# A decoder layer on eight cores: opening's last tiles and bias moved up, divisions one a slot, squares on ScalarE, sums behind copies, row loads spread in the output projection

## The diff under test

In the opening's list, the pieces of row tiles 10 and 11 (`sq`, `sc`, `tr`), the loads `cs` and the store `bw` move ahead, and the copies of transposed tiles 9 to 11 go from VectorE to ScalarE. The softmax division `fin` becomes four pieces in four slots. The squares `sqy` of the convolution's output go from GpSimd to ScalarE, in two halves, and the sums `s1` and `s2` stand behind the next copies `cv`. `sc` joins the pieces that a head's copy goes ahead of. The first MLP item's relu is taken in parts between the last norms. The row loads 12 to 15 of the output projection each wait for the residual add of the tile nine before. A one-column activation stands at the start of ScalarE's program.

```diff
-            ("kw", 2), ("ka", 0), ("ka", 1), job_half(1, 1, "Q", 0), job_half(0, 1, "Q", 1), job_half(1, 1, "Q", 1),
-            job_half(0, 1, "Q", 2), ("km", 0), ("cw", 3, 1), job_half(1, 1, "Q", 2), ("oh",), ("qr", 0), job_half(0, 1, "Q", 3),
-            job_half(1, 1, "Q", 3), ("cw", 4, 0), ("tr", 9), ("gate", 0), ("mx", 0, 0), ("bw", 0), ("hw", 0), ("hw", 1), ("br", 0),
-            job_half(0, 1, "g", 0), ("mx", 0, 1), ("cw", 4, 1), job_half(1, 1, "g", 0), ("cs", 2), ("mx", 0, 2), job_half(0, 1, "a", 0),
-            ("sq", 10), ("mx", 0, 3), ("ldx", 12), ("sel", 0), job_half(1, 1, "a", 0), ("hw", 2), ("von", 0),
-            job_half(0, 1, "g", 1), ("ldx", 13), job_half(1, 1, "g", 1), job_half(0, 1, "a", 1), ("bt", 0), job_half(1, 1, "a", 1),
-            job_half(0, 1, "g", 2), job_half(1, 1, "g", 2), ("sq", 11), ("sc", 10), ("sc", 11), job_half(0, 1, "a", 2),
-            job_half(1, 1, "a", 2), job_half(0, 1, "g", 3), job_half(1, 1, "g", 3), ("tr", 10), job_half(0, 1, "a", 3), ("tr", 11),
+            ("kw", 2), ("ka", 0), ("ka", 1), ("cs", 2), job_half(1, 1, "Q", 0), job_half(0, 1, "Q", 1), job_half(1, 1, "Q", 1),
+            job_half(0, 1, "Q", 2), ("km", 0), ("cw", 3, 1), job_half(1, 1, "Q", 2), ("oh",), ("bw", 0), ("qr", 0), job_half(0, 1, "Q", 3),
+            job_half(1, 1, "Q", 3), ("cw", 4, 0), ("tr", 9), ("gate", 0), ("mx", 0, 0), ("sq", 10), ("hw", 0), ("hw", 1), ("br", 0),
+            job_half(0, 1, "g", 0), ("mx", 0, 1), ("cw", 4, 1), job_half(1, 1, "g", 0), ("mx", 0, 2), job_half(0, 1, "a", 0),
+            ("sq", 11), ("mx", 0, 3), ("ldx", 12), ("sel", 0), ("sc", 10), job_half(1, 1, "a", 0), ("hw", 2), ("von", 0),
+            job_half(0, 1, "g", 1), ("ldx", 13), job_half(1, 1, "g", 1), job_half(0, 1, "a", 1), ("bt", 0), ("sc", 11), job_half(1, 1, "a", 1),
+            ("tr", 10), job_half(0, 1, "g", 2), job_half(1, 1, "g", 2), job_half(0, 1, "a", 2),
+            job_half(1, 1, "a", 2), ("tr", 11), job_half(0, 1, "g", 3), job_half(1, 1, "g", 3), job_half(0, 1, "a", 3),
...
-            for kind, k in zip(("den", "rec", "rw", "bc", "fin") if m < 7 else ("den",), lag):
+            for kind, k in zip(("den", "rec", "rw", "bc") if m < 7 else ("den",), lag):
                 slots[e + k][1].insert(0, (kind, m))
+            for q in range(4 if m < 7 else 0):
+                slots[e + lag[4] + q][1].insert(0, ("fin", m, q))
...
-                at(s_[2] + 1, ("s1", u // 4), ("sqy", u // 4))
-                at(s_[2] + 6, ("s2", u // 4))
+                at(s_[2] + 1, ("sqy", u // 4, 0))
+                at(s_[2] + 2, ("sqy", u // 4, 1))
+                at(14 + (3 * u + 5) * 40 // 48 + 1 if u < 15 else s_[2] + 1, ("s1", u // 4))
+                at(14 + (3 * u + 11) * 40 // 48 + 1 if u < 15 else s_[2] + 4, ("s2", u // 4))
...
-        at(120, ("h1", 10), ("h1", 11), ("h1", 12), ("h1", 13))
+        at(120, ("h1", 10), ("h1", 11))
...
             if kind == "tr":
-                return "a" if item[1] < 8 and item[1] % 2 == 0 else "v"
+                return "a" if item[1] < 8 and item[1] % 2 == 0 or 9 <= item[1] < 12 else "v"
...
         # ScalarE
+                elif kind == "sqy":
+                    ct, half = item[1:]
+                    cols = slice(1024 * half, 1024 * half + 1024)
+                    wait_read(act, ("cv", 4 * ct + 3))
+                    if ct >= 1:
+                        act.wait_ge(v_s2.h, ct)
+                    a_sqy.on(act.activation(out=sq[:, cols], in_=yv[:, ct].rearrange("p b c -> p (b c)")[:, cols], func=AF.Square))
...
+            act.wait_ge(d_ident.h, 16)
+            act.activation(out=warm[:], in_=ident[:, 0:1], func=AF.Square)
...
             for i in range(16):
+                if i == 13:
+                    up_act(0, [0])
                 if i + 2 < 16:
                     rms_act(i + 2, i + 2)
+                if i == 13:
+                    up_act(0, [1])
+                turn_hn(i)
                 if i == 14:
-                    up_act(0)
-                turn_hn(i)
+                    up_act(0, [2, 3])
...
         # VectorE
-                    dve.wait_ge(p_sqy.h, ct + 1)
+                    dve.wait_ge(a_sqy.h, 2 * ct + 2)
...
-                    if head and (item[0] in ("km", "mx", "sel", "s1", "s2", "ls", "ln", "co", "bd") or item[0] == "job" and JOBS[item[1]][1] == "a"):
+                    if head and (item[0] in ("sc", "km", "mx", "sel", "s1", "s2", "ls", "ln", "co", "bd") or item[0] == "job" and JOBS[item[1]][1] == "a"):
...
             for i in range(16):
                 if i + 2 < 16:
                     add_op(i + 2)
+                if i == 14:
+                    up_dve(0, [0, 1])
                 if i + 1 < 16:
                     scale_hn(i + 1)
...
                 if i == 14:
-                    up_dve(0)
+                    up_dve(0, [2, 3])
...
         # GpSimd
                 elif kind == "fin":
-                    m = item[1]
+                    m, q = item[1:]
+                    n = 4 * m + q
...
-                    pool.wait_ge(v_un.h, 4 * m + 4)
+                    pool.wait_ge(v_un.h, n + 1)
...
-                elif kind == "sqy":
-                    ct = item[1]
-                    own_done(p_sqy)
-                    wait_read(pool, ("cv", 4 * ct + 3))
-                    if ct >= 1:
-                        pool.wait_ge(v_s2.h, ct)
-                    yb = yv[:, ct].rearrange("p b c -> p (b c)")
-                    p_sqy.on(pool.tensor_tensor(out=sq, in0=yb, in1=yb, op=ALU.mult))
...
         # SyncE
             write_rc(7)
             spread_rc(7)
-            for i in range(14, 16):
+            for i in range(12, 16):
+                sp.wait_ge(v_h1.h, i - 8)
                 load_h1(i)
```

More of the change, by code:

```diff
@@ L95, in build_program @@
         mhalf1 = sb("mhalf1", [128, 1])
+        warm = sb("warm", [128, 1])
         st4 = sb("st4", [128, 3, 4])
@@ L279, in build_program @@
         d_cvc, v_bz, p_bd, v_bd, v_hc, t_cv = sem("d_cvc"), sem("v_bz"), sem("p_bd"), sem("v_bd"), sem("v_hc"), sem("t_cv")
-        p_sqy, v_s1, v_s2, t_mom = sem("p_sqy"), sem("v_s1"), sem("v_s2"), sem("t_mom")
+        a_sqy, v_s1, v_s2, t_mom = sem("a_sqy"), sem("v_s1"), sem("v_s2"), sem("t_mom")
         v_lnm, p_lnr, v_ln, a_th, v_cv = sem("v_lnm"), sem("p_lnr"), sem("v_ln"), sem("a_th"), sem("v_cv")
@@ L1329, in piece @@
                 elif kind == "fin":
-                    m = item[1]
+                    m, q = item[1:]
+                    n = 4 * m + q
+                    c, h = divmod(n, NH)
+                    r0 = 64 * (h % 2)
                     own_done(p_fin)
                     pool.wait_ge(d_bc.h, 32 * (m + 1))
-                    pool.wait_ge(v_un.h, 4 * m + 4)
+                    pool.wait_ge(v_un.h, n + 1)
                     if m == 0:
@@ L1336, in piece @@
                         pool.wait_ge(v_wc.h, 20)
[L1337 to L1341, removed]
+                    p_fin.on(pool.tensor_tensor(out=MX[r0:r0 + 64, h // 2, 512 * c:512 * (c + 1)], in0=un[r0:r0 + 64, un_slot(n), :],
+                                                in1=rbc[r0:r0 + 64, q // 2, :], op=ALU.mult))
                 elif kind == "bd":
```

## What the kernel has to compute

```python
def reference(x, ...):                      # x: (4, 4096, 1024) float32
    xn = rms_norm(x, g_mix_norm)
    q, k, v, u = split(xn @ w_in)           # 512 + 512 + 512 + 1024 columns
    attn = moba_attention(rope(q), rope(k), v)   # own block causal, plus the top 3 of the past blocks of 256
    conv = conformer_conv(u, ...)           # GLU, causal depthwise conv(31), layer_norm, swish
    h = x + concat([attn, conv]) @ w_out
    hn = rms_norm(h, g_mlp_norm)
    h = h + square(relu(hn @ w_mlp_in)) @ w_mlp_out      # 4096 wide
    return rms_norm(h, g_final)
```

## The kernel as it stood

| | |
|---|---|
| time, median | 1104.71 us (lowest 1100.92) |
| profiled execution, its own time | 1102.57 us |
| its span, slowest core (core 6) | 1100.9 us (the cores: 1084.4 to 1100.9) |
| TensorE busy | 1024.8 us, 93% |
| VectorE busy | 624.7 us, 57% |
| ScalarE busy | 520.3 us, 47% |
| GpSimd busy | 159.9 us, 15% |
| mean granted TensorE clock, core 6 | 0.986 |

### Profiler output for the unedited kernel

One profiled execution on the slowest core, in us unless ns is written; L12 is line 12 of the kernel. 1 busy time (PEld: TensorE's weight loads), 2 busy tenths in 40 slices (PEclk: granted clock), 3 DMA queues, 4 the chain that ended last, 5 costly groups with the idle time before them and its releaser, 6 DMA issues.

```text
span 1100.9 us, 17497 instructions; the slowest of 8 cores (1084.4 to 1100.9 us)
## 1 busy us (share of the span) xinstructions
PE 1024.8 (93%) x5260; PEld 495.0 (45%) x5362; DVE 624.7 (57%) x969; ACT 520.3 (47%) x693; POOL 159.9 (15%) x193
## 2 busy tenths in 40 slices
PE   4988989999999999989888989999999999999995
PEld 2444545454444454754333434444444444444442
DVE  2785355444442345886944646565656565656587
ACT  5534356576766768657982432222222222222143
POOL 1111033011300202743421200000000000000023
PEclk9999999999999999999999999999999999999998
DMA  8968244243412216413388653121212121312034
GB/s 281 313 203 260 65 133 126 77 117 91 125 49 55 67 30 167 119 46 117 101 277 168 166 131 107 48 101 53 97 57 97 57 96 58 93 62 77 1 126 180
DMA packets 74985, 126.41 MB, mean 115 GB/s; under 512 B 24048, under 2 KB 41072, under 8 KB 74352
## 3 DMA queue, kind: packets, MB, share of 16 engines
q1 hardware_dynamic: 57712, 121.05, 35.7%
q10 hardware_dynamic: 17184, 4.25, 2.5%
HBM read 103.65 MB, written 17.37 MB: 110 GB/s over the span
## 4 chain that ended last, share of the span: by engine, by line
PE 76%; DMA 6%; issue 5%; DVE 5%; ACT 3%; SPq 2%; POOL 2%; ACTq 0%; DVEq 0%; POOLq 0%
PE ps_JB L743 19%; PE ps_SA L762 18%; PE ps_SA L584 10%; PE ps_JB L645 9%; PE ps_OB L607 7%; PE ps_JB L640 3%; PE ps_SA L726 3%; DMA sb_BIG<-sb_BIG 2%; ACT sb_BIG L851 2%; PE ps_JB L607 2%; DMA sb_BIG<-w_in 1%; DMA q_scratch<-sb_BIG 1%; DVE sb_BIG L1284 1%; PE ps_SA L640 1%; PE ps_TB L618 1%
## 5 line engine op out<-in xcount | busy, mean ns | idle before, releaser
L851 ACT ACTIVATE sb_BIG<-ps_SA 128x1024 bf16<-128x1024 f32 (+1 forms) x288 | 278.9, 998 | 89.3 <-PE ps_SA L584 66.3
L743 PE MATMUL ps_JB<-sb_BIG 128*128 128x512 bf16 x1002 | 227.2, 381 | 4.9 <-ACT sb_BIG L896 3.8
L762 PE MATMUL ps_SA<-sb_BIG 128*128 128x512 bf16 x1005 | 226.3, 379 | 4.6 <-DVE sb_BIG L1284 1.8
L896 ACT ACTIVATE sb_BIG<-ps_JB 128x512 f32<-128x512 f32 x128 | 76.0, 596 | 296.0 <-PE ps_JB L743 291.8
L1284 DVE TENSOR_TENSOR sb_BIG<-ps_SA,sb_BIG 128x1024 f32<-128x1024 f32 x128 | 156.6, 1224 | 53.6 <-PE ps_SA L762 53.4
L584 PE MATMUL ps_SA<-sb_BIG 80*128 80x512 bf16 (+3 forms) x640 | 175.3, 355 | 11.7 <-ACT sb_BIG L851 9.5
L743 PEld LDWEIGHTS ps_JB<-sb_BIG 128*128 128x128 bf16 x1024 | 100.4, 98 | 126.4 <-issue 7.1
L762 PEld LDWEIGHTS ps_SA<-sb_BIG 128*128 128x128 bf16 x1024 | 96.7, 98 | 128.9 <-issue 23.4
L1234 DVE TENSOR_TENSOR sb_BIG<-sb_BIG 128x512 bf16<-128x512 f32 x128 | 88.3, 691 | 115.8 <-ACT sb_BIG L896 115.7
L645 PE MATMUL ps_JB<-sb_BIG 128*128 128x512 bf16 x526 | 132.1, 382 | 7.1 <-DVE sb_BIG L1148 3.2
L607 PE MATMUL ps_OB<-sb_BIG 128*128 128x512 bf16 (+3 forms) x493 | 129.1, 349 | 6.5 <-DVE sb_BIG L1186 5.0
(11 more groups left out here) (132 smaller groups left out, 965.7 us busy)
## 6 DMA issues: line engine op xcount, KB each, us to landing
sb_BIG<-w_m SPq DMA_DIRECT2D x32, 1024.0 KB, 6.1
sb_BIG<-x_loc SPq DMA_DIRECT2D x48, 512.0 KB, 6.3
sb_BIG<-w_in SPq DMA_DIRECT2D x10, 1024.0 KB, 13.3
y<-sb_BIG SPq DMA_DIRECT2D x15, 512.0 KB, 2.6
sb_BIG<-r_scratch SPq DMA_DIRECT2D x16, 256.0 KB, 4.2
sb_BIG<-k_scratch SPq DMA_DIRECT2D x8, 512.0 KB, 5.6
sb_BIG<-wtap SPq DMA_DIRECT2D x8, 512.0 KB, 4.6
sb_BIG<-w_out SPq DMA_DIRECT2D x8, 512.0 KB, 5.6
```

Of the source, the lines that this page charges most:

```text
L743: ins = pe.matmul(JB[ft % 2][:], lhsT=W1B[fb % 2][:, k, ft * 128:(ft + 1) * 128], rhs=HN[:, k, 512 * tc:512 * (tc + 1)], start=(k == 0), s ...
L762: ins = pe.matmul(SA[ti % 2][:, half * 512:(half + 1) * 512], lhsT=FF[:, ii % 2, ft, 128 * ti:128 * (ti + 1)], rhs=W2B[:, fb % 2, ft, half ...
L851: a_exp.on(act.activation(out=PTb[:, wi % 3, 0:w], in_=SA[wi % 2][:, 0:w], func=AF.Exp, scale=0.125))
L896: a_rl.on(act.activation(out=rl[:, ft % 2, :], in_=JB[ft % 2][:], func=AF.Relu))
```

## Forecast, written ahead of the run

TensorE, busy 1024.8 of 1100.9 us, was taken as the bound. Waits of 15.3 us plus 7 us for the clock made 22 us, counted at about 65%, some 14 us; the forecast was 1089 us, range 1078 to 1101.

## On the chip

The kernel now needs 1.4% less time.

The changed kernel takes 1085.88 us (median; 1085.44 to 1087.94) against 1102.82 us for the kernel before: a ratio of 0.9864, with a 95% interval of 0.9824 to 0.9903. That is 1.4% faster, beyond the interval and short of 2%. One of the four executions of the kernel before, at 1188.86 us, ran in a slower state of the chip, and the ratio and every later time leave such executions out: the kernel before then stands at 1100.92 us, 15.0 us above the changed one.

The account below looks back on a forecast made before the run.

Parts of the forecast that it names:

- about 65% of 22 us: Whole kernel: share of the waits and clock loss counted as gain, some 14 us, because waits move and squares are new work.
- The main cause: the convolution: Convolution: TensorE's 4.8 us wait for VectorE's bias add goes, with squares on ScalarE and sums no longer ahead of it.
- The opening, 3.0 us: End of the opening: a projection's 3.0 us wait for a transposed tile's copy goes, as tiles 10 and 11 come earlier.
- The output projection, 4.7 us: Output projection: TensorE's 4.7 us wait for the residual add goes, as row loads ahead of a 6.97 us transposing DMA are spaced.
- The MLP's start, 2.8 us: MLP's start: one 2.8 us wait for ScalarE's relu goes, the relu now standing between the last norms.
- The clock, 7 us as an estimate: Four wait places: work lost at lower granted clock, 3.4 us in the 4.7 us stall's stretch, 7 us taken for all.
- The divisions: Softmax divisions, placed one a slot: claimed to be worth next to nothing.
- The early activation: Activation at the start of ScalarE's program: claimed to be worth next to nothing.
- The strongest way to the other side: A ScalarE square awaits a late VectorE add, delaying exponentials; row loads still meet transposes: about 1110 us; over 2% slower, chance 0.03.

## Looking back

### Why the prediction was right, and where its parts were not

The prediction said 1089 us in a range of 1078 to 1101, and most likely within 2%. Measured were 1085.88 us, a gain of 15.0 us over the 1100.92 us of the kernel before, where the prediction counted 15.7 from the 1104.71 us it started from. Its own sum does not give that: about 65% of 22 us is 14 us, which leads to 1091 us and not to 1089. Direction and size hold as a whole; its terms do not all, and that they add up so well is partly luck, for one was worth nothing, others were too large and 3.1 us came from where nothing was expected. Point by point:

**The main cause: the convolution, 4.8 us.** The prediction read a TensorE wait of 4.8 us for VectorE's bias add as removable. It was the right term: the stretch fell from 77.7 to 72.9 us in the mean, on every core, the largest single part of the 10.8 us that the mean core gained. That the 4.8 us of the wait came back as 4.8 us is partly chance. The squares on ScalarE brought a new wait of 1.7 us for exponentials, so TensorE's idle time there fell only from 5.4 to 2.2 us in the mean; the rest is the granted clock, which stood at 1.2 GHz for a while on every core before (0.96 of full speed over the stretch, in the mean) and on three of eight after (0.99). It named two reasons as if they added, the squares off GpSimd and the sums behind the bias adds. The runs show that either is enough. With the squares put back alone the stretch took 72.3 us, with the sums put back alone 72.6, with both put back 78.3, and with the squares alone moved in the kernel before 72.9. In time the convolution is a little under half of the gain: the squares alone took 6.7 us off the kernel before, and the change without the squares' and the sums' move still took 8.2 us off. The mechanism is a queue on VectorE: three scalings that take 6 us beside GpSimd's square instead of 2.8 without it, then a sum of 2.3 us, then the bias add that frees a PSUM bank. With only the slow scalings there, TensorE waits 1.3 us for the bias add, with only the sum not at all; with both it waits 4.8 us.

Why the scaling is slow is in the kernel before: the square ran from 466.48 to 470.21 us, one scaling began at 466.79 and ended at 470.76, 0.55 us behind the square's end, where scalings alone take 0.69. The Trainium skill (SBUF — State Buffer, section "Who interferes with whom") has VectorE, in its two-port modes, which such a scaling can enter, share one pair of ports with GpSimd; the one that comes first holds it to its instruction's end while the other blocks. The trace agrees, with these numbers. The same section says that a reduction on VectorE never contends; the trace agrees: the sums took 2.27 to 2.29 us with and without GpSimd at work beside them.

**The opening, 3.0 us: this step failed.** The prediction counted the wait for a transposed tile's copy as gone. It went, but TensorE then waited 1.7 to 3.9 us for a weight cast instead (the copy had cost 1.7 to 3.1), the granted clock between 60 and 80 us fell to 0.83 to 0.91 on five of eight cores, where it had been 1.00 on all, and the opening took 85.7 us in the mean against 85.5. The square of row tile 10, moved ahead, waits on ScalarE for its row to arrive and holds up the cast behind it, as the timeline of the kernel after, core 6, shows:

```profile
65.26 1.06 ACT L801 ACTIVATE sb_BIG<-sb_BIG 128x1024 bf16<-128x1024 f32 x1 [2.25 <-DMA sb_BIG<-x_loc]
...
66.31 1.32 ACT L812 ACTIVATE sb_BIG<-sb_BIG,sb_vecs 128x512 bf16<-128x512 f32 x2
...
67.78 2.45 PE L651 MATMUL ps_SA<-sb_BIG 128*128 128x512 bf16 x8 [3.16 <-ACT sb_BIG L812]
```

With the old order put back into the changed kernel the wait for the copy returned (4.9 us on the slowest core), and the time was 1086.12 us, among the 1086.04 to 1087.06 us of three kernels with the new order on the same chip. The prediction checked what the moved pieces released, and not what their new place held up.

**The output projection, 4.7 us: too large for the mean core, and the reason holds only in part.** The prediction blamed row loads that delay a transposing DMA. On the slowest cores the stage fell from 62.6 to 56.8 us, but in the mean only from 57.7 to 55.9: the 4.7 us were read from the one core where they were largest. Spreading the loads alone in the kernel before gave 56.3 us in the mean and no gain in time that can be measured (a ratio of 0.9985, 0.9964 to 1.0006); putting them back into the changed kernel gave 56.2, and with the relu put back too 55.7. The loads do have a part: in seven kernels with them spread the third transposing DMA took at most 2.8 us on any core, in the kernel before up to 6.97, and 5.63 with the squares alone moved there. But in the two kernels with the loads put back into the change it took at most 4.10 and 2.67, and the stage stays short; what else in the change shortens it is open. How long the transposes take differs from core to core in one execution, 1.25 us for most and 6.97 us for one on the slowest core before.

**The MLP's start, 2.8 us: right mechanism, too large.** The longest wait for the relu fell from 2.8 to 0.5 us on the slowest core; with relu and row loads put back it was 1.4 us there, and the MLP was 1.2 us longer in the mean than with the row loads put back alone. Over all kernels run, the MLP took 459.5 us in the mean with the relu between the norms and 460.8 without. So the term is worth about 1 us.

**The clock, 7 us as an estimate.** Core 6 of before ran at a mean granted clock of 0.986 over 1100.9 us, core 5 of after at 0.990 over 1084.5: 15.4 and 10.8 us of clock not granted, 4.6 us less; in the mean of the cores it was 9.3 and 7.5, 1.8 us less. The 7 us were too large. In the output projection of before TensorE stood idle for the 4.7 us up to 604.9 us, and the granted clock was 0.50, that is 1.2 GHz, from 604.9 to 610.3 us, which costs about 2.7 us; the stretch, at 0.83 before, is at 1.00 after. In the mean more came back in the convolution (above), and some was lost in the opening. The Trainium skill (TensorE: Matmul & The Clock Gate, section "Part 1: The HAM clock gate") names 1.2 and 2.4 GHz as the two states and idleness as what lowers the clock; the trace agrees, with 0.50 of the full clock right behind the stall and 1.00 in the stretch without it.

**Not foreseen: the chunks ahead of the convolution, 3.1 us in the mean.** Chunks 0 to 2, the attention ahead of the convolution, became 1.6, 0.7 and 0.8 us shorter. The divisions, called worth next to nothing, are: with them put back in one piece, chunk 1 took 105.5 us instead of 105.1, but chunk 2 took 141.8 instead of 142.2 and the convolution stretch 72.0 instead of 72.9, so splitting them won nothing there. The opening's old order left both chunks at 105.1 and 142.2 us. What is left for chunk 2 and most likely for chunk 1 is the one word `sc` (the scaling of a row tile) in the list of pieces that a head's copy goes ahead of on VectorE, since TensorE's wait for those copies fell on all cores, from 3.2 to 3.8 us to 2.0 to 2.3; this was argued by elimination, not run alone. Chunk 0 differed by more than its gain between runs (78.5 to 80.2 us with the opening and the divisions of the change; 80.1 with the squares alone in the kernel before), and its 1.6 us stay open. The early activation, also called worth next to nothing, was not run alone.

**The strongest way to the other side** did not come: a square on ScalarE could have waited for a late bias add and held back the exponentials. TensorE's waits for exponentials in that stretch are two, 1.7 us together, where the kernel before had none, so the risk was real and small.

### What to carry to other kernels

When two parts of a change remove the same wait, undoing each alone shows nothing; undo them together, or add one alone to the kernel before, before calling either worthless. Read a wait on all cores before it goes into a sum: where every core had it (4.8 us here) the stage got shorter on every core; where it was largest on the slowest core (4.7 us there, none to 3.4 on the others) the mean core won 1.8 us. When a long instruction goes to another engine, count what waits there behind it (1.7 us here). And when a piece moves ahead in an in-order queue, ask what it waits for at its new place and who stands behind it there.

### What the runs showed of the hardware

A VectorE scaling of 32 x 1024 that takes 0.69 us took 3.97 us beside one GpSimd square of two SBUF inputs, and a copy of 128 x 256 in bf16, 0.22 us alone, took 1.95 us beside one. A square of 128 x 2048 in fp32 costs ScalarE 2 x 1.05 us and GpSimd 3.60 us. A transposing DMA of one row tile takes 1.25 us for the most part, and up to 6.97 us among row loads, on some cores and not on others in the same execution.
